# Thirty-three products on constants, placed in three waits of TensorE

## The edit

A new event `keep.<bank>.<count>.<number>` of TensorE runs `count` products of a 128x128 constant with itself (the identity matrix; the zeroed state before the constants are loaded) into the first 128 columns of a bank. Nothing reads the results. It is placed three times, always with bank_t: 5 products after the first part of the kernel, 12 after the last part of the first half's projections, 16 ahead of `RS.1.0`. Before them TensorE waits until bank_t's last turned matrix has been read. ScalarE also waits for `acc_free` at g ahead of its own wait for the vs groups.

```diff
 PE_ORDER = """
-    warm p16 turn.0.0 p4 turn.0.1 ...
+    warm p1 keep.t.5.0 p15 turn.0.0 p4 turn.0.1 ...
-    turn.0.7 p21 RS.0.0 p9 RS.0.1 p3 Z.0.0 ...
+    turn.0.7 p21 RS.0.0 p7 keep.t.12.1 p2 RS.0.1 p3 Z.0.0 ...
-    KS.4 p8 nh.0 p2 RS.1.1 RkT.1 p4 nh.1 p18 RS.1.0 RkT.0 ...
+    KS.4 p8 nh.0 p2 RS.1.1 RkT.1 p4 nh.1 p18 keep.t.16.2 RS.1.0 RkT.0 ...
 """
...
-            events.append((kind, *map(int, numbers)))
+            events.append((kind, *(int(n) if n.isdigit() else n for n in numbers)))
...
+TURNS_BEFORE = {ev: sum(e[0] in ON_T for e in ORDER["pe"][:n]) for n, ev in enumerate(ORDER["pe"]) if ev[0] == "keep"}
...
+                elif kind == "keep":
+
+                    n, left = TURNS_BEFORE[ev], ident[:]
+                    if ev[1] == "a":
+                        spare = take_a(NEXT_A[ev])[:, 0:P]
+                    elif ev[1] == "d":
+                        spare = take_d(NEXT_D[ev])[:, 0:P]
+                    else:
+                        spare = bank_t[:, 0:P]
+                        if n >= 1:
+                            pe.wait_ge(t_free_dve if to_dve(T_ORDER[n - 1]) else t_free_act, T_FREED[n - 1])
+                    if n == 0:
+                        pe.wait_ge(zeroed, 1)
+                        left = g_state[:, 0]
+                    for _ in range(ev[2]):
+                        mm(spare, left, left, start=True, stop=True)
...
                 if name == "vs":
+                    act.wait_ge(acc_free, g)
                     act.wait_ge(vs_ready, HT * half + what + 1)
                     act.sem_inc(acc_free, 1)
                     return
```

More of the change, by code:

```diff
@@ L153 @@
 PE_ORDER = """
[L154 to L165, removed]
+    warm p1 keep.t.5.0 p15 turn.0.0 p4 turn.0.1 p5 turn.0.2 p4 turn.0.3 p9 knT.0.0 p1 knT.0.1 p1 knT.0.2 p1 knT.0.3 p2 Dc.0 E.0
@@ new lines @@
+    p1 G.0 turn.0.4 p3 E.1 p1 G.1 turn.0.5 E.2 p1 G.2 p2 E.3 p1 turn.0.6 G.3 p4 turn.0.7 p21 RS.0.0 p7 keep.t.12.1 p2 RS.0.1 p3
+    Z.0.0 Z.1.0 U.0.0 W.0.0 Z.2.0 U.1.0 W.1.0 Z.3.0 U.2.0 W.2.0 Z.0.1 U.3.0 W.3.0 Z.1.1 U.0.1 Z.2.1 U.1.1 V.0 Z.3.1 U.2.1 S.0
+    U.3.1 p1 KS.1 p2 V.1 p1 S.1 p2 KS.2 p2 V.2 p1 S.2 p2 KS.3 p4 V.3 p2 S.3 turn.1.0 p1 turn.1.1 p3 turn.1.2 p3 turn.1.3 p9
+    knT.1.0 p1 knT.1.1 p1 knT.1.2 p1 knT.1.3 p2 Dc.1 E.4 p1 G.4 turn.1.4 p3 turn.1.5 E.5 p1 G.5 p2 turn.1.6 p2 E.6 turn.1.7 p1
@@ new lines @@
+    G.6 p1 E.7 p1 G.7 p1 E.8 KS.4 p8 nh.0 p2 RS.1.1 RkT.1 p4 nh.1 p18 keep.t.16.2 RS.1.0 RkT.0 p4 Z.4.0 Z.5.0 vwT U.4.0 W.4.0
+    Z.6.0 U.5.0 W.5.0 Z.7.0 U.6.0 p1 W.6.0 Z.4.1 U.7.0 W.7.0 Z.5.1 U.4.1 Z.6.1 U.5.1 V.4 Z.7.1 U.6.1 p1 S.4 U.7.1 p3 KS.5 p3 V.5
+    p2 S.5 p3 KS.6 p3 V.6 nkv p1 S.6 p2 qT p1 KS.7 nqT V.7 p3 ncs.0 p1 qnT p1 qdT AT ncs.1 p1 RqT ns2.0.2 p1 RS2 p1 ncT.0 ncT.1
+    p4 O p5 RO ns2.0.0 p4 ns2.0.1 p1 oT.0 p1 ns2.1.1 p2 ns2.1.2 npT.0.0 npT.0.1 p2 ns2.1.0 npT.0.2 npT.1.0 p1 npT.1.1 npT.1.2
@@ L166 @@
+    ns2.2.0 p1 ns2.2.2 npT.2.0 no2.0 npT.2.1 ns2.2.1 npT.2.2 npT.3.0 noT.0 p1 npT.3.1 npT.3.2 ns2.3.0 p3 ns2.3.2 p1 ns2.3.1 p1
+    npT.4.0 npT.4.1 p1 npT.4.2 p1 npT.5.0 p1 npT.5.1 npT.5.2 p1 no2.1 npT.6.0 p5 npT.6.1 npT.6.2 noT.1 oT.1 no2.2 npT.7.0
+    npT.7.1 noT.2 npT.7.2 p1 no2.3 p1 noT.3 p2 oT.2 p13 mT.0 p2 mT.1 p7
 """
@@ L284 @@
 T_ORDER = [ev for ev in ORDER["pe"] if ev[0] in ON_T]
+TURNS_BEFORE = {ev: sum(e[0] in ON_T for e in ORDER["pe"][:n]) for n, ev in enumerate(ORDER["pe"]) if ev[0] == "keep"}
+NEXT_A, NEXT_D = ({ev: next(e for e in ORDER["pe"][n:] if e[0] in kinds) for n, ev in enumerate(ORDER["pe"]) if ev[:2] == ("keep", which)}
+                  for kinds, which in ((ON_A, "a"), (ON_D, "d")))
 T_FREED = [sum(to_dve(e) == to_dve(ev) for e in T_ORDER[:n + 1]) for n, ev in enumerate(T_ORDER)]
```

## The computation

```python
h = x @ w_in                       # (1024, 1024) @ (1024, D_IN)
ra_q, ..., gd_qkv, ..., ns_q, ..., merge = split(h)
ret = retention(rotary(ra_q), rotary(ra_k), ra_v)        # 4 heads x 128
qkv = silu(causal_conv(gd_qkv, conv_w))
gdn = gated_delta_net(q, k, v, beta, g)                  # chunks of 64, triangular solve
o_c = nsa(ns_q, ns_kc, ns_vc, ns_ks, ns_vs, ns_kw, ns_vw, ...)   # compressed, selected, window
mixed = g_a * (o_a @ w_br_a) + g_b * (o_b @ w_br_b) + g_c * (o_c @ w_br_c)
return layer_norm(ALPHA * x + mixed @ w_out + ple, ln_g, ln_b)
```

## Where the time went without the edit

| | |
|---|---|
| time, median of 3 (lowest, highest) | 559.6 us (558.55, 562.29) |
| profiled execution: its time | 560.15 us |
| its span, slowest core (all cores) | 558.3 us (549.8 to 558.3) |
| TensorE busy | 518.5 us, 93% |
| VectorE busy | 391.4 us, 70% |
| ScalarE busy | 267.9 us, 48% |
| granted TensorE clock, mean of each core | 0.981 to 0.989 |

### Its profile

One profiled execution on the slowest core, in us unless ns is written; L12 is line 12 of the kernel. 1 busy time (PEld: TensorE's weight loads), 2 busy tenths in 40 slices (PEclk: granted clock), 3 DMA queues, 4 the chain that ended last, 5 costly groups with the idle time before them and its releaser, 6 DMA issues.

```text
span 558.3 us, 8513 instructions; the slowest of 8 cores (549.8 to 558.3 us)
## 1 busy us (share of the span) xinstructions
PE 518.5 (93%) x3263; PEld 430.6 (77%) x3263; DVE 391.4 (70%) x749; ACT 267.9 (48%) x392; POOL 83.4 (15%) x103
## 2 busy tenths in 40 slices
PE   6999989899979999988999987999999999999984
PEld 3978867789979989866799977998776555787562
DVE  3456989769863376989636972668799857767686
ACT  4444565522332224555523321535554789892560
POOL 2000043050341002033033143000211000000000
PEclk9899999999979999999999997999999999999998
DMA  8492222444750222222065345328777874755960
GB/s 201 124 305 99 77 82 70 95 133 115 192 128 2 76 74 66 89 76 72 26 144 194 114 123 132 124 76 265 258 236 237 245 291 141 228 198 159 301 258 38
DMA packets 47640, 81.80 MB, mean 147 GB/s; under 512 B 26992, under 2 KB 28016, under 8 KB 47216
## 3 DMA queue, kind: packets, MB, share of 16 engines
q1 hardware_dynamic: 47600, 81.26, 47.7%
HBM read 78.10 MB, written 3.15 MB: 146 GB/s over the span
## 4 chain that ended last, share of the span: by engine, by line
PE 68%; DVE 11%; DMA 9%; ACT 7%; issue 3%; SPq 1%; DVEq 0%; ACTq 0%
PE acc L749 14%; PE acc L751 13%; PE acc L750 13%; DMA w_raw_sb<-units 5%; PE acc L832 4%; DVE w_both_sb L1360 2%; DVE mg_sb L1382 2%; ACT w_both_sb L1180 2%; PE bank_t L772 2%; PE bank_d L1046 2%; PE bank_a L1052 2%; PE bank_a L1061 2%; PE acc L816 1%; PE bank_a L898 1%; PE bank_d L980 1%
## 5 line engine op out<-in xcount | busy, mean ns | idle before, releaser
L1360 DVE TENSOR_TENSOR w_both_sb<-w_raw_sb,w_both_sb 128x1024 fp32r<-128x1024 f32 x79 | 97.2, 1247 | 45.0 <-ACT w_both_sb L1180 43.8
L1180 ACT ACTIVATE w_both_sb<-w_raw_sb 128x1024 fp32r<-128x1024 f32 x79 | 82.2, 1054 | 50.6 <-DMA w_raw_sb<-units 41.7
L749 PE MATMUL acc<-w_both_sb,x_hi_sb 128*128 128x256 f32 (+1 forms) x294 | 93.3, 317 | 7.1 <-DVE x_lo_sb L1351 4.1
L749 PE MATMUL acc<-x_hi_sb,w_both_sb 128*128 128x512 f32 (+2 forms) x224 | 89.5, 400 | 0.0
L751 PE MATMUL acc<-w_both_sb,x_lo_sb 128*128 128x256 f32 (+1 forms) x294 | 89.1, 303 | 0.0
L750 PE MATMUL acc<-w_both_sb,x_hi_sb 128*128 128x256 f32 (+1 forms) x294 | 89.1, 303 | 0.0
L751 PE MATMUL acc<-x_hi_sb,w_both_sb 128*128 128x512 f32 (+2 forms) x224 | 83.5, 373 | 0.0
L750 PE MATMUL acc<-x_lo_sb,w_both_sb 128*128 128x512 f32 (+2 forms) x224 | 83.4, 372 | 0.0
L749 PEld LDWEIGHTS acc<-w_both_sb,x_hi_sb 128*128 128x128 f32 x294 | 58.0, 197 | 13.3 <-issue 7.4
L750 PEld LDWEIGHTS acc<-w_both_sb,x_hi_sb 128*128 128x128 f32 x294 | 58.1, 198 | 2.2 <-issue 1.2
L751 PEld LDWEIGHTS acc<-w_both_sb,x_lo_sb 128*128 128x128 f32 x294 | 58.0, 197 | 1.7
(11 more groups left out here) (323 smaller groups left out, 955.5 us busy)
## 6 DMA issues: line engine op xcount, KB each, us to landing
w_raw_sb<-units SPq DMA_DIRECT2D x48, 512.0 KB, 5.0
w_raw_sb<-halves SPq DMA_DIRECT2D x42, 512.0 KB, 4.8
x_raw_sb<-halves SPq DMA_DIRECT2D x32, 512.0 KB, 5.1
x_raw_sb<-x_t SPq DMA_DIRECT2D x8, 256.0 KB, 9.2
w_sb<-w SPq DMA_DIRECT2D x2, 1024.0 KB, 7.2
x_raw_sb<-x_t SPq DMA_DIRECT2D x4, 512.0 KB, 6.9
nsa_dram<-stage_sb SPq DMA_DIRECT2D x4, 256.0 KB, 3.6
kv_c_sb<-nsa_dram SPq DMA_DIRECT2D x16, 64.0 KB, 4.0
```

Of the source, the lines that this page charges most:

```text
L749: mm(dst, left_hi, right_hi, start=first, stop=False, skip_group_check=True)
L1180: act.activation(w_h, w_r, ACT.Copy).then_inc(w_hi_done, 1)
L1360: dve.tensor_tensor(w_l, w_r, w_h.bitcast(F32), ALU.subtract).then_inc(w_split, 1)
```

## On the chip

About level: a run takes 0.41% less time than it did.

| | before | with the change |
|---|---|---|
| time, median (lowest of all) | 560.36 us (558.55) | 558.01 us (554.64) |
| ratio, 95% interval | | 0.9959, 0.9940 to 0.9977 |
| span of the profiled slowest core | 558.3 us | 557.5 us |
| granted clock, mean of each core | 0.981 to 0.989 | 0.992 to 0.998 |

The kernel is 0.4% faster, some 2.3 us (0.0041 x 560.4). A second measurement of the unaltered change gave 0.9964 (0.9944 to 0.9983). Ratios, and means over several executions, take undisturbed executions alone, since in the others some cores show a lower clock whatever the kernel.

The account below looks back on a forecast made before the run. TensorE was taken as what the rest waits for, 68% of the chain that ended last. Regained clock of 2.3 + 1.2 = 3.5 us gave 559.6 - 3.5 = 556.1 us, range 553.0 to 559.8 us.

Parts of the forecast that it names:

- the third: Wait ahead of `RS.1.0`, 16 products: full clock would return 2.4 us, counted about half, 1.2 us, as 2.7 us stay idle.
- the second: Wait after the first half's projections, 12 products: full clock would return 2.6 us, counted nearly whole, 2.3 us.
- The length of the products: All three waits: eight products take 0.89 us, so additions last 0.55, 1.3, 1.8 us, leaving 2.4, 2.7, 2.7 us idle.
- The first place: Wait after the kernel's first part: five products too few and too early to matter; full clock would return 1.7 us.
- The way to the other side: At the waits: idle 2.7 us still halve the clock, products overrun short waits, ScalarE's wait delays; about 1 us more, 560.6 us.

## Afterwards

### Why the prediction came out as it did

The change was forecast to win 3.5 us; it won about 2.3 us (ratio 0.9959, 0.9940 to 0.9977). The direction was right, and so was the mechanism as far as the clock goes: products in the waits keep it. Wrong were the sizes of two of the three places, in opposite directions: the third was counted at 1.2 us and gave 2.2 us, the second was counted at 2.3 us and its stage gave 0.1 us. That the sum came out close is in part luck, since these two misses partly cancel.

**Main cause.** The kernel is faster because the 16 products in the wait ahead of `RS.1.0` keep TensorE at 2.4 GHz. Before, the clock fell there to 1.2 GHz (granted 0.50) on all eight cores, for 3.4 or 6.8 us; with the change on none. The work from `RS.1.0` to the last level-0 Z group (products of the delta net) went from 14.22 to 12.06 us (mean of the cores). With these 16 products alone the whole kernel took 0.9961 of its time before, as with the whole change, and the mean of the eight cores over 12 executions was 2.1 us shorter, which is what that stage gained. Everything behind that point takes 206.1 us in both kernels, so the gain reaches the end. The Trainium skill says of this in "TensorE: Matmul & The Clock Gate", Part 1: "the default state is throttled, and activity releases the throttle." The traces agree: with products whose results nobody reads in this wait, the clock stayed whole behind it on 32 of 32 profiled cores; with nothing in it, on 4 of 32.

**The length of the products.** The prediction took a row "0.89 us, x8" for eight products. It is four products: a float32 product of this size leaves two records, one every 0.11 us (3.57 us for 32 of them, from the first at 334.71 us to `RS.1.0` at 338.28 us). So the additions take 1.1, 2.7 and 3.6 us and not 0.55, 1.3 and 1.8 us, and the third leaves no idle time on half of the cores instead of 2.7 us. With 8 products in that place, 1.95 us in the trace, which is the length the prediction had in mind, the clock did fall on five of eight cores and the stage took 13.07 us: about half the gain, as it had said for what it took to be sixteen. Its term of 1.2 us should have been 2.2 us. The Trainium skill, "FP8 and Floating Point Precision", TensorE Precision Notes, gives "True FP32: 4 passes through PE array"; an estimate by it is 4 x 128 columns / 2.4 GHz = 0.21 us a product, and the trace agrees within 5% (3.57 us / 16 = 0.22 us).

**The second place, the step that failed most.** The 12 products stand in the wait for the split of x at the start of the second half. The prediction counted 2.3 us there, on the ground that little is lost behind it. Even the time at half clock was read on the slowest core alone: the low stretch lasted 6.8 us there, but 3.4 us on four of the eight cores. The clock was held behind this wait itself on all 16 cores of two profiles, and still the stage behind it took 23.03 us instead of 23.16 us. The work now arrives at `RS.0.1` 0.8 to 2.3 us before VectorE has finished the rotated keys for it, and waits; at half clock it had arrived late. That this wait is where the gain went is shown by moving `RS.0.1` two parts later: with the change the stage fell to 21.20 us and the kernel to 0.9889 of its time before, while the same move without the products gave 1.0006 and left the stage at 23.13 us. The new wait can also undo what made it: on three of the 16 cores the clock fell at the end of one of 1.93 to 2.31 us or within 1.2 us behind it, and the stage took 25 us.

**The first place.** The prediction took the five products for nothing, and the trace does not speak against it: behind five products and 2.16 us of idleness the clock still fell (granted 0.50 at 16 us). With the products this stretch is never under 0.87 us, where without them it was 0 to 0.6 us on the cores whose operands come at once. Those are not the slowest cores, and no loss was measured; nor was this place measured alone.

**The way to the other side.** It was forecast that idle time left over might halve the clock all the same, that the products might run into the work where the wait is short, and that ScalarE's added wait might delay. The first is true of fewer products (8) in the third place and not of the 16 used. The second can be no more than some 0.4 us in the third place, an estimate from the shortest wait there with the products, 3.41 us, and without them, 3.00 us; no loss was seen. ScalarE's wait was measured alone, at 1.0016 (0.9997 to 1.0035): no clear effect.

**What stays open.** Without the 16 products but with the other 17 and ScalarE's added wait, the kernel took 0.9969 (0.9944 to 0.9994), more than the second stage can account for (23.00 us against 23.16 us). This was not one execution: over 12 of them the mean of the eight cores was 2.1 us shorter than before, as with the 16 products alone, while the whole change gave 3.0 us. So the 17 other products seem to be worth something, 0.9 us beside the 16 and 2.1 us without them, and where it comes from is not shown. In the profile without the 16 products the third stage took 13.43 us, because three of eight cores kept their clock in a wait that no product filled, against one of 24 cores in the three profiles with no products at all; ScalarE's wait is not the reason. The stretch from the start to `RS.0.0` was also shorter in the profiles with the first products, 135.5 us against 136.2 us on average, but the kernels without them differ by 1.1 us among themselves. By the slowest core the parts' gains (0.4% and 0.3%) add up to more than the whole's (0.4%), a difference that their intervals allow for; by the mean core, 4.2 us against 3.0 us, part of what each gives alone is the same gain.

### What to carry to other kernels

Products on constants in a wait are worth the clock of the work behind it only if they fill enough of the wait: here 3.6 us of them did, where the waits without them are 3.0 to 5.3 us, and 1.8 us did on three cores of eight. Count them by their time in the trace (two records to a float32 product here). Then ask what the faster work meets next: a gain turned into a wait for another engine can be won back by moving that operation later in TensorE's order, which here was worth nothing before the clock was held and some 2 us after. And cut all cores' timelines at the same instructions before judging a change of 0.4%, since the slowest core differs by some us from one execution to the next.

### What the runs showed of the hardware that was not expected

- The clock fell even behind waits of 1.92 to 2.31 us ahead of `RS.0.1`, on four of 24 cores; and it was kept in unfilled waits of 3.0 to 3.6 us ahead of `RS.1.0`, also on four cores. With the same wait of 3.63 us one core kept it and another lost it. So no length of idle time by itself tells whether it falls.
- What a low stretch cost depended on its length. Those inside the kernel lasted 3.4 or 6.8 us in all nine profiles. The third stage took 12.1 us without one, 13.4 to 13.7 us with the shorter and 13.8 to 14.9 us with the longer.
- The mean granted clock went from 0.987 to 0.995 (mean over cores and executions, the second measurement of the change) and the mean core from 552.3 to 549.3 us. With `RS.0.1` moved as well, on the other chip, it was 0.996 and 547.1 us, against 552.6 us before: nearly the same clock, and 2.4 us more gained.
